# Hybrid decoder layer on eight cores: set-up tables, weight casts and loads of the first tile rearranged

### What does this kernel compute?

```python
h = rmsnorm(x, g_pre); proj = h @ w_in               # x (32, 2048, 1024) f32, w_in (1024, 2048)
u_pool, u_ssm, q = split(proj[..., :1024])           # 384, 384, 256 columns
gate = proj[..., 1024:]
y_pool = pool_mixer(u_pool, w_pool, pool_scale)      # causal means of 2, 4, 8, 16 minus identity, linear map per group
# S5: 24 groups of 16 channels, 64 complex states each
lam_bar = exp(lam * dt); b_bar = (lam_bar - 1) / lam * B
hs = scan(lam_bar * h + b_bar @ u_ssm); y = real(C @ hs) + d_skip * u_ssm
y_ssm = glu(gelu(y) @ w_glu)
k, v = split(rmsnorm(mem, g_mem) @ w_kv)             # mem (32, 256, 1024)
y_att = softmax(q @ k.T / 8) @ v                     # 4 heads of 64
y = concat(y_pool, y_ssm, y_att) * silu(gate)
out = x + rmsnorm(y @ w_out, g_post)
```

### What was edited?

The first tile alone is changed. Input tables are computed in six operations over all 12 columns of pairs and not in four quarters of six; coefficient tables in two halves and not four quarters. Weight casts of u and q, and the absolute value of the rotation turns, go from VectorE to ScalarE. The u weights are two loads of 768 KB on SyncE's queue, between the first blocks of x, and no longer eight on ScalarE's; those of q and the pool are two and four loads. A nine-value row comes with lam_tab, so the powers do not wait for bc_tab. TensorE computes the local matrices' partial products alternately for the two halves of the rows, and the memory's transposes and projection go behind the fold.

```diff
...
@@ -156,7 +156,8 @@
...
         lpos[0] = 10256
-        sm_all = carve(36, F32)
+        sm_all = carve(45, F32)
+        krow = Area(sm_all.base[:, 36:45])
         sm = {k: Area(sm_all.base[:, 12 * i:12 * i + 12]) for i, k in enumerate(("are", "aim", "ldt"))}
@@ -169,7 +170,8 @@
...
         Tgf = Tg.base.bitcast(F32)
-        tA, tB = Area(Tgf[:, 0:768]), Area(Tgf[:, 768:1536])
+        tA, tB = Area(Tgf[:, 0:864]), Area(W3_t[:].bitcast(F32)[:, 0:864])
+        wA, wB = Area(late[:, 7168:8704]), Area(late[:, 8704:10240])
         Kb = PT
...
@@ -354,18 +356,27 @@
...
 
+            def load_w4(buf, dc, nd, c0, m, s, step=None):
+                src = w_in_d[dc * 128:(dc + nd) * 128, c0:c0 + m].rearrange("(k p) c -> p k c", p=128)
+                e.dma_start(out=buf.v([[step or m, nd], [1, m]]), in_=src).then_inc(s.sem, 16)
+
             load(sm_all, sm_d, sm_ld)
...
             load_front(("x", 0, 0))
+            load_w4(u_stage[0], 0, 4, 0, 384, wu_ld[0])
+            load_front(("x", 0, 1))
+            load_w4(u_stage[4], 4, 4, 0, 384, wu_ld[1])
+            load_front(("x", 0, 2))
+            load_front(("x", 0, 3))
             load(smb_all, smb_d, smb_ld)
-            for j in range(1, 8):
+            for j in range(4, 8):
                 load_front(("x", 0, j))
-            for dc in range(8):
-                load_w(q_stage[dc], dc, 384, 256, wq_ld)
+            load_w4(q_stage[0], 0, 4, 384, 256, wq_ld)
+            load_w4(q_stage[4], 4, 4, 384, 256, wq_ld)
             load(wps, w_pool_d, wps_ld, np_=96)
             load(psc, pscale_d.partition_broadcast(96), wps_ld, np_=96)
-            for dc in range(8):
-                load_w(p_stage[dc], dc, 640, 384, wp_ld[dc // 2])
+            for k in range(4):
+                load_w4(p_stage[2 * k], 2 * k, 2, 640, 384, wp_ld[k], 1024)
             load_front(("m", 0, 0))
@@ -500,6 +511,7 @@
...
                     e.wait_ge(lam_fun.sem, lam_fun.at(1))
+                    e.wait_ge(wr_ready.sem, 1)
                 e.activation(out=T3.v([[129, 4], [1, 128]], off=1), in_=rQ.v([[1, 4], [0, 128]], off=4 * c),
@@ -565,11 +577,9 @@
...
             e.dma_start(out=identf.v(), in_=ident_d).then_inc(ident_ld.sem, 16)
-            for dc in range(8):
-                e.dma_start(out=u_stage[dc].v(), in_=w_in_d[dc * 128:(dc + 1) * 128, 0:384]
-                            ).then_inc(wu_ld[dc // 4].sem, 16)
             e.wait_ge(sm_ld.sem, 16)
             e.activation(out=sm["dt"].v(), in_=sm["ldt"].v(), func=AF.Exp).then_inc(lam_dt.sem, 1)
+            square(fronts[0])
             e.wait_ge(lam_args.sem, 1)
@@ -582,6 +592,8 @@
...
                 e.wait_ge(turns.sem, 1)
+                e.activation(out=cosT.v(), in_=sinT.v(), func=AF.Abs).then_inc(tables.sem, 1)
+                e.wait_ge(tables.sem, 1)
                 e.activation(out=sinT.v(), in_=sinT.v(), func=AF.Sin, scale=-TWO_PI).then_inc(tables.sem, 1)
@@ -609,17 +621,32 @@
...
 
-            square(fronts[0])
+            def w_cast(dc, c0, m, stage, s):
+                e.activation(out=wi.v([[1, m]], off=dc * 2048 + c0), in_=stage[dc].v(), func=AF.Copy,
+                             scale=small.v([[1, 1]], off=dc)).then_inc(s.sem, 1)
+
+            def u_casts(k):
+                e.wait_ge(wu_ld[k].sem, 16)
+                for dc in range(4 * k, 4 * k + 4):
+                    w_cast(dc, 0, 384, u_stage, u_cast)
+
             square(fronts[1])
-            for j in range(8):
+            u_casts(0)
+            square(fronts[2])
+            hT_copy(0, 0)
+            u_casts(1)
+            for j in range(1, 8):
                 if j + 2 < 8:
...
                 hT_copy(0, j)
+            e.wait_ge(wq_ld.sem, 32)
+            for dc in range(8):
+                w_cast(dc, 384, 256, q_stage, q_cast)
             w1_copy(0)
+            w1_copy(1)
+            w1_copy(2)
             square(fronts[8])
-            w1_copy(1)
             square(fronts[9])
-            w1_copy(2)
             q_copy(0, 0)
...
@@ -913,20 +940,6 @@
...
 
-            def w_cast(dc, c0, m, stage, s):
-                e.tensor_scalar(out=wi.v([[1, m]], off=dc * 2048 + c0), in0=stage[dc].v(),
-                                scalar1=small.v([[1, 1]], off=dc), scalar2=None, op0=ALU.mult).then_inc(s.sem, 1)
-
-            def u_casts(k):
-                e.wait_ge(wu_ld[k].sem, 64)
-                for dc in range(4 * k, 4 * k + 4):
-                    w_cast(dc, 0, 384, u_stage, u_cast)
-
-            def q_casts():
-                e.wait_ge(wq_ld.sem, 128)
-                for dc in range(8):
-                    w_cast(dc, 384, 256, q_stage, q_cast)
-
             def arguments():
@@ -934,9 +947,8 @@
...
                 stt(sm["f0"].v(), t2.v(), MAGIC, t1.v(), ALU.subtract, ALU.subtract)
-                e.wait_ge(smb_ld.sem, 16)
                 d = [[12, 9], [1, 12]]
-                steps = mrow.v([[1, 9], [0, 12]])
+                steps = krow.v([[1, 9], [0, 12]])
                 tt(ka.v(d), steps, sm["f0"].v([[0, 9], [1, 12]]), ALU.mult)
@@ -955,8 +967,7 @@
...
                 ts(sinT.v(), cosT.v(), MAGIC, ALU.add)
-                stt(sinT.v(), sinT.v(), MAGIC, cosT.v(), ALU.subtract, ALU.subtract)
-                stt(cosT.v(), sinT.v(), -1.0, sinT.v(), ALU.mult, ALU.max, turns)
+                stt(sinT.v(), sinT.v(), MAGIC, cosT.v(), ALU.subtract, ALU.subtract, turns)
 
@@ -982,24 +993,28 @@
...
 
-            def w1_tables(quarter):
-                o = 3 * quarter
-                er, ei = Er.v([[1, 3], [12, 8], [0, 16]], off=o), Ei.v([[1, 3], [12, 8], [0, 16]], off=o)
-                br = smb["bre"].v([[16, 3], [0, 8], [1, 16]], off=16 * o)
-                bi = smb["bim"].v([[16, 3], [0, 8], [1, 16]], off=16 * o)
-                d = [[128, 3], [16, 8], [1, 16]]
-                if quarter == 0:
-                    e.wait_ge(fr_h.sem, fr_h.at("x", 0, 3))
-                cmul(Wr.v(d, off=128 * o), Wi.v(d, off=128 * o), er, ei, br, bi, tA.v(d), tB.v(d))
-                e.wait_ge(vset.sem, cnt[0])
-                e.nop().then_inc(wr_ready.sem, 1)
-
-            def cl_tables(quarter):
-                o = 3 * quarter
-                lr, li = Lr.v([[1, 3], [12, 9], [0, 16]], off=o), Li.v([[1, 3], [12, 9], [0, 16]], off=o)
-                cre = smb["cre"].v([[16, 3], [0, 9], [1, 16]], off=16 * o)
-                cim = smb["cim"].v([[16, 3], [0, 9], [1, 16]], off=16 * o)
-                d = [[144, 3], [16, 9], [1, 16]]
+            def w1_tables(part, step):
+                er, ei = Er.v([[1, 12], [12, 8], [0, 16]]), Ei.v([[1, 12], [12, 8], [0, 16]])
+                br = smb["bre"].v([[16, 12], [0, 8], [1, 16]])
+                bi = smb["bim"].v([[16, 12], [0, 8], [1, 16]])
+                d = [[128, 12], [16, 8], [1, 16]]
+                if part == 0 and step == 0:
+                    e.wait_ge(smb_ld.sem, 16)
+                if step == 0:
+                    tt(wA.v(d), er, (bi if part else br), ALU.mult)
+                elif step == 1:
+                    tt(wB.v(d), ei, (br if part else bi), ALU.mult)
+                elif part == 0:
+                    tt(Wr.v(d), wA.v(d), wB.v(d), ALU.subtract)
+                else:
+                    tt(Wi.v(d), wA.v(d), wB.v(d), ALU.add, wr_ready)
+
+            def cl_tables(half):
+                o = 6 * half
+                lr, li = Lr.v([[1, 6], [12, 9], [0, 16]], off=o), Li.v([[1, 6], [12, 9], [0, 16]], off=o)
+                cre = smb["cre"].v([[16, 6], [0, 9], [1, 16]], off=16 * o)
+                cim = smb["cim"].v([[16, 6], [0, 9], [1, 16]], off=16 * o)
+                d = [[144, 6], [16, 9], [1, 16]]
                 tt(tA.v(d), lr, cre, ALU.mult)
@@ -1037,39 +1052,38 @@
...
             lam_powers()
+            input_coefficient()
             h_scale(("x", 0, 1))
-            u_casts(0)
+            tap_coefficients()
             h_scale(("x", 0, 2))
-            u_casts(1)
-            input_coefficient()
+            w1_tables(0, 0)
             h_scale(("x", 0, 3))
-            tap_coefficients()
+            u_copy(0, 0)
+            w1_tables(0, 1)
             h_scale(("x", 0, 4))
-            u_copy(0, 0)
-            w1_tables(0)
+            u_copy(0, 1)
+            w1_tables(0, 2)
             h_scale(("x", 0, 5))
-            u_copy(0, 1)
-            w1_tables(1)
+            u_copy(0, 2)
+            w1_tables(1, 0)
             h_scale(("x", 0, 6))
-            u_copy(0, 2)
+            u_copy(0, 3)
             h_scale(("x", 0, 7))
-            u_copy(0, 3)
-            w1_tables(2)
+            w1_tables(1, 1)
             u_copy(0, 4)
             u_copy(0, 5)
-            w1_tables(3)
+            w1_tables(1, 2)
             u_copy(0, 6)
-            q_casts()
             u_copy(0, 7)
...
             h_scale(("m", 0, 1))
-            mem_copy(0)
             carry_in(0, 0)
...
             rotate_in(0, 0, 1)
-            for quarter in range(4):
-                cl_tables(quarter)
```

(53 more changed lines are left out.)

### What does the profiler show before the change?

How to read it: one execution, slowest core, us unless ns; L and a number is a source line. 1 busy time by engine, 2 the same in 40 slices (tenths; PEclk the granted TensorE clock), 3 DMA queues, 4 the chain that set the end, 5 groups by cost and what they waited for, 6 DMA issues and landing times.

```text
span 1052.2 us, 18083 instructions; the slowest of 8 cores (1045.0 to 1052.2 us)
## 1 busy us (share of the span) xinstructions
PE 953.0 (91%) x6184; PEld 480.2 (46%) x6184; DVE 736.3 (70%) x868; ACT 640.2 (61%) x923; POOL 172.4 (16%) x219
## 2 busy tenths in 40 slices
PE   1478968999899999999899999999899999999986
PEld 0246534544555344544455344544555344544433
DVE  2678659566868568656968578656968577756957
ACT  4346575656584676657584676657584676656534
POOL 1210201301121111301121111301131111301020
PEclk9898999999999999999999999999999999999999
DMA  8912811318531481319431582219441582028243
GB/s 243 243 29 71 162 33 55 108 19 203 140 112 50 101 219 54 108 21 204 138 121 41 104 218 77 85 25 213 124 124 38 125 196 81 22 43 210 69 160 160
DMA packets 37209, 119.56 MB, mean 114 GB/s; under 512 B 4416, under 2 KB 9216, under 8 KB 37120
## 3 DMA queue, kind: packets, MB, share of 16 engines
q1 hardware_dynamic: 25024, 83.66, 23.7%
q0 software_dynamic: 10800, 33.10, 19.3%
q10 hardware_dynamic: 1296, 1.64, 0.6%
HBM read 88.57 MB, written 33.55 MB: 116 GB/s over the span
## 4 chain that ended last, share of the span: by engine, by line
PE 64%; DVE 14%; DMA 10%; issue 6%; ACT 4%; ACTq 1%; DVEq 1%; POOL 0%; POOLq 0%; SPq 0%
PE ps_all L1301 24%; PE ps_all L1484 15%; PE ps_all L1280 8%; PE ps_all L1294 6%; DMA late<-x 4%; DMA out<-late 3%; PE ps_all L1267 3%; DVE SA L889 2%; DMA Gt<-w_in 2%; PE ps_all L1429 2%; DVE late L828 2%; PE ps_all L1407 1%; ACT PT L455 1%; DVE late L808 1%; PE ps_all L1329 1%
## 5 line engine op out<-in xcount | busy, mean ns | idle before, releaser
L1301 PE MATMUL ps_all<-hT,wi 128*128 128x512 bf16 x1664 | 383.3, 387 | 4.5 <-DVE wi L917 1.9
L1301 PEld LDWEIGHTS ps_all<-hT,wi 128*128 128x128 bf16 x1664 | 160.2, 99 | 195.7 <-issue 20.4
L1484 PE MATMUL ps_all<-late,Gt 128*128 128x512 bf16 x1024 | 237.7, 381 | 3.1 <-DVE Gt L871 2.6
L849 DVE SCALAR_TENSOR_TENSOR late<-ps_all,st_out,gpost 128x1024 f32<-128x1024 f32 x64 | 82.1, 1282 | 119.1 <-ACT st_out L482 72.0
L1484 PEld LDWEIGHTS ps_all<-late,Gt 128*128 128x128 bf16 x1024 | 94.1, 98 | 128.9 <-issue 27.1
L1185 POOL DMA_DIRECT2D late<-x x56 | 47.8, 854 | 338.1 <-DVE late L849 338.1
L1172 POOL TENSOR_TENSOR st_in<-st_in,small 128x1 f32<-128x1 f32 x72 | 56.5, 785 | 283.8 <-ACT ld L417 283.8
L473 ACT ACTIVATE hb<-ps_all 128x1024 bf16<-128x1024 f32 x64 | 65.4, 1023 | 61.6 <-PE ps_all L1484 59.0
L1280 PE MATMUL ps_all<-wi,hT 128*128 128x384 bf16 x512 | 99.0, 340 | 3.4 <-DVE Um L756 2.4
L424 ACT ACTIVATE hT<-ps_all 128x1024 bf16<-128x1024 bf16 x64 | 65.9, 1029 | 50.3 <-PE ps_all L1267 34.3
L751 DVE TENSOR_SCALAR hb<-xn,st_in 128x1024 bf16<-128x1024 f32 x67 | 50.0, 751 | 50.0 <-POOL st_in L1172 48.9
(11 more groups left out here) (145 smaller groups left out, 1160.6 us busy)
## 6 DMA issues: line engine op xcount, KB each, us to landing
out<-late SPq DMA_DIRECT2D x64, 512.0 KB, 4.7
xn<-x SPq DMA_DIRECT2D x59, 512.0 KB, 4.2
late<-x POOLq DMA_DIRECT2D x56, 512.0 KB, 6.4
xn<-mem SPq DMA_DIRECT2D x8, 512.0 KB, 3.7
Gt<-w_in SPq DMA_DIRECT2D x8, 512.0 KB, 4.8
wi<-x SPq DMA_DIRECT2D x8, 512.0 KB, 9.9
late<-w_out POOLq DMA_DIRECT2D x8, 256.0 KB, 12.3
Gt<-w_in ACTq DMA_DIRECT2D x8, 192.0 KB, 12.4
```

The source lines that it names most:

```text
L849: e.scalar_tensor_tensor(out=on[k].v(), in0=out_bank(n, j).v(), scalar=st_out.v([[1, 1]], off=o + 2), in1=gpost.v(), op0=ALU.mult, op1=ALU ...
L1301: ins = e.matmul(bank.v([[1, 512]], off=512 * h), lhsT=wi.v([[1, 128]], off=dc * 2048 + col), rhs=hT.v([[1, 512]], off=dc * 1024 + 512 * h ...
L1484: ins = e.matmul(out_bank(n, j).v([[1, 512]], off=512 * h), lhsT=Gt.v([[1, 128]], off=c * 1024 + j * 128), rhs=wo.v([[1, 512]], off=c * 10 ...
```

### What were the times without the change?

| | before |
|---|---|
| median of 3 runs | 1057.95 us (1057.28 to 1059.7) |
| profiled execution, its own time | 1053.73 us |
| its span, slowest core (core 4) | 1052.2 us |
| spans of the eight cores | 1045.0 to 1052.2 us |
| PE (TensorE matmul) busy | 953.0 us, 91% |
| DVE (VectorE) busy | 736.3 us, 70% |
| ACT (ScalarE) busy | 640.2 us, 61% |
| POOL (GpSimd) busy | 172.4 us, 16% |
| mean granted TensorE clock of that core | 0.978 |
| DMA | 119.56 MB, mean 114 GB/s |

### Did it help?

Change in run time: +0.58%.

The changed kernel takes 1065.59 us (median of 5 runs, lowest 1064.15), the kernel before 1057.81 us (median of 5): ratio 1.0058, 95% interval 1.0038 to 1.0079. It is slower by 6 us, where 13 us less had been forecast. Runs in which the cores of a die showed a lower granted clock are left out of the ratio.

What follows compares the result with a forecast made beforehand. The first tile was taken as bound by start-up, with TensorE busy about half the time up to 60 us. Terms: 15 - 2.5 + 1.5 = 14 us, of which 13 were taken: 1045 us, range 1039 to 1053.

Steps and rivals of the forecast that it cites:

- everything after the fold is one chain that moves along as a whole: After the fold: PE, ScalarE and VectorE form one chain, so an earlier fold moves all later work along with it.
- 1 us lost for the missing filler: At the fold on TensorE: without the memory transposes as filler, a cost of 1 us.
- a query projection near 51 us: First tile's start: the query projection, at 66.55 us before, starts near 51 us, 15 us earlier together.
- 6 us of earlier weights: Start-up loads: u weights there before 20 us, so the first u block can start about 6 us earlier.
- 9 us less VectorE work: VectorE, 28.4 to 64.7 us: weight casts (3.9 + 1.1 us) and 4.1 us of input tables go, 9 us off.
- the mean clock up to 60 us perhaps to rise: First 60 us: the mean clock may rise as the gaps shrink; no size given.
- 10.6 had been forecast: Input tables on VectorE: six operations of 1536 at about 1.77 us each, 10.6 us in all, 4.1 less.
- the share given to them: Coefficient tables in halves: a gain of about 1.5 us, given jointly with the alternated local matrices.
- The alternated local matrices: TensorE's local matrices: a gain of about 1.5 us, given jointly with the coefficient tables in halves.
- 2.5 us with the filler: Costs: 16 casts on ScalarE, 1.5 us of magnitudes before the sines, 1 us of missing filler; about 2.5 us back.
- The rival for the slower side: ScalarE's in-order casts and squares hold transposed copies; projection no earlier, magnitudes add: 1061 us; slower given 0.05.
- The chance of 0.05 for slower: Whole kernel: chance 0.05 of a slower result, beside 0.91 faster and 0.04 the same.

### Why was the prediction wrong?

**Main cause.** The kernel became slower because the memory's transposes went behind the fold on TensorE, while on VectorE the copy that waits for them stood ahead of the second half of the coefficient tables. VectorE idled 11.47 us with 6.9 us of ready table work behind the copy, and the local matrices started at 111.12 us, 4.95 later than in the kernel before, after being 4.5 us ahead at the pool projection (95.80 against 100.28). With that half of the tables moved ahead of the copy and nothing else, the ratio to the kernel before went from 1.0058 to 0.9979 (0.9958 to 1.0); with the memory work put back whole it was 0.9958 (0.9937 to 0.9979); and the memory move alone, made on the kernel before, gave 1.0101 (1.0057 to 1.0145). The move costs 10.6 us inside the change and 10.7 us alone, with 3 and 5 us to either side by the intervals.

**The step that failed outright** is that everything after the fold is one chain that moves along as a whole, with 1 us lost for the missing filler. I counted the move as filler on TensorE and did not follow its consumer on VectorE. The first in-order queue to stop was VectorE's, at 88.55 us; TensorE stopped for the tables only at 106.4, and waited 4.7 us. The filler was undersized too. Without the memory's projection, 3.5 us of matmuls in the kernel before, the fold took 16.4 us (79.38 to 95.80) in place of 17.4 (82.92 to 100.28). With the tables ahead of the copy but the memory work still behind the fold the local matrices started at 105.40 us, with the memory work put back at 102.28: 3.1 us by the traces, 2.2 by the ratios, a difference not clear of their intervals, where 1 had been said. The Trainium skill, PSUM — Partial Sum Buffer, section "Engine vs sequencer instructions", calls the queues of ScalarE, VectorE and GpSimd strict FIFO; this trace agrees, with 11.47 us of idle time in front of work that depended on nothing outstanding.

**The second step that failed** is the start: a query projection near 51 us was forecast, from 6 us of earlier weights plus 9 us less VectorE work. It started at 59.86, against 66.55 before: a gain of 6.7 and not 15. The weights did come early (their casts ran at 15.11 and 20.55 us, and the first u block at 26.52 against 35.51, 9 us sooner and not 6). But from there to the query projection the changed kernel took 33.3 us and the kernel before 31.0, so the 9 us less work on VectorE gave nothing in that stretch; 1.4 us of them, the first four weight casts at 21.58, had not even been in it. VectorE and TensorE took turns, 6.85 us for each of four blocks: block j's matmuls, its copy, a table operation of 1.75 us, the scaling of block j+4, its transposes, the next block. Neither engine was the limit; VectorE idled 3.93 us and TensorE about 3.3 us in each round. Subtracting busy time of one engine from a stretch assumed that the engine was full. With the four scalings placed one step earlier, no work added or removed, two of the rounds took 2.8 us and a third 4.4, the query projection started at 47.34 us and the ratio to the kernel before was 0.9913 (0.988 to 0.9946), although the idle time ahead of the memory's copy was still there.

**The clock went the other way at the costly place.** I had expected the mean clock up to 60 us perhaps to rise. It did not: the first four u blocks took 2.76 or 2.77 us each, in the kernel before 2.76, 2.13, 2.56 and 2.64. And in the wait for the tables TensorE stood idle for 4.7 us, after which the granted clock in the first local matrices was 0.50, the 1.2 GHz level:

```profile
111.00:115.00 4.00, 3.88 (x33) 2.76 (x34) 0.17 (x1) 1.22 (x1) 0.00 (x0) 0.50 0.00 0
```

(window, length, TensorE, its loads, VectorE, ScalarE, GpSimd, granted clock, DMA share, GB/s). In the kernel before, where the local matrices followed a pool chunk at once, it was 1.00 from 106 to 125 us; with the tables moved ahead of the copy, where TensorE waited 0.9 us, it was 1.00 too and the first 32 matmuls took 1.92 us. In the changed kernel the first 32 took 3.60 us against 1.85 for the next 32, and the pool chunk 2.73 against 1.83: 2.65 us more, which is how a lag of 4.95 us grew to 7.6.

**What was right or nearly so.** The work taken off VectorE was sized well: six operations of 1536 elements took 1.75 us each, 10.5 in all, where 10.6 had been forecast against 14.7 before. The Trainium skill, VectorE: DVE Perf Modes, section on the TRN2 errata, gives (N+151)/0.96 ns for the addition of two fp32 tensors of N columns, by which 1757 ns is an estimate for 1536; the products here took 1752 ns in the mean, which agrees. The coefficient tables saved more than the share given to them: two halves of 6.9 us each (81.69 to 88.55 for the first), 14.0 us where they ran back to back, against four quarters that took 17.5 us together (85.50 to 102.99). That is 3.5 us, but all of it in VectorE time that the idle wait swallowed. The alternated local matrices gave nothing: 1.85 us for 32 matmuls at full clock, in either order. What was to be paid on the way from the query projection to the fold, 2.5 us with the filler, came to 3.2 us of lead (first fold matmul at 79.38 against 82.92). Of these, 1.6 us lie in the rotation tables with their added magnitudes (one operation of 1.52 us); the other 1.6 lie ahead of them, where ScalarE now does its copies and squares in another order.

**The rival for the slower side** named ScalarE's casts and squares as the hold-up, with 1061 us. The sign came true and half the size (3 us more was said, 6 measured), but by luck, since the mechanism was another: ScalarE's u casts took 2.1 us each time, and in the rounds it was ScalarE that waited for TensorE's transposes, 18.7 us in four waits. The chance of 0.05 for slower was far too low for a change that reorders three in-order queues.

### What carries over to other kernels?

When work is moved later on one engine, find its consumer on every other engine and look at what stands behind that consumer in program order; move the consumer too, or put the independent work ahead of it. Before subtracting saved work from a stretch, check that the engine is busy through it: when two engines show alternating idle times that each name the other, the round trip is the cost. Here issuing one item of work a step earlier brought the local matrices forward by 12.2 us. An idle wait in front of dense matmuls is paid twice where the clock drops in it, here 2.65 us on top of 4.95.

### What did the runs show of the hardware?

The granted clock of the profile read 1.00 from 24 to 50 us in the changed kernel (core 0), while its u blocks took 2.57 us on the chain for 8 matmuls of 384 columns, 0.32 us each, a rate of 1.2 GHz; in the second tile the same block took 1.30 us, 0.16 each. On the other seven cores of that execution it read 0.65 to 1.00 from 26 to 50 us, though their first four u blocks took much the same time as those of core 0 (2.40 to 2.77 us in the timelines). With the scalings moved, the stretch from 24 to 50 us read 0.93, lower than 1.00, and two of the blocks ran in 1.46 us. So in these traces, early in the span, the durations tell the level and this column doesn't. The Trainium skill, TensorE: Matmul & The Clock Gate, section "Seeing it yourself", warns that such clock events have been seen to be unreliable; this trace agrees, for its first 50 us.
